# Conditioning units of the second product taken one unit later, their columns after a block's last unit

### What is the reference?

```python
sh1, sc1, gt1, sh2, sc2, gt2 = adaln(c, w_mod[layer], b_mod[layer])   # silu(c) @ w_mod + b_mod, in six parts
...
h_lat = modulate(rmsnorm(x_lat, norm_mlp_pre[layer]), sh2[:, None], sc2[:, None])
x_lat = x_lat + gt2[:, None] * rmsnorm(sq_relu_mlp(h_lat, w_mlp_in[layer], w_mlp_out[layer]),
                                       norm_mlp_post[layer])
```

### What does the change do?

In an odd block, two conditioning units are taken behind the second unit and two behind the third, instead of behind the first and second; the turning to columns comes behind the fourth unit instead of the third. ScalarE splits the next block's third and fourth unit ahead of the copy of the columns, instead of the third ahead of it and the fourth behind it. Nothing is added or left out.

```diff
@@ in GEMM_PE, block_
                     if between is not None and k == after:
                         between()
-                    if late is not None and k < 2:
-                        if k == 0:
+                    if late is not None and k in (1, 2):
+                        if k == 1:
                             pe.wait_ge(folded, blk)
-                        late_rows(late, blk - MLP[1], (2 * k, 2 * k + 1))
-                    if late is not None and k == 2:
+                        late_rows(late, blk - MLP[1], (2 * k - 2, 2 * k - 1))
+                    if late is not None and k == 3:
                         late_columns(late)
@@ in GEMM_ACT, split_and_turn
                 split(grp, slots=(0, 1), late=i + 1)
                 act.wait_ge(ada_unit, ADA_UNITS + 4 * (i + 1))
                 act.activation(rs[:, :, :].rearrange("p a t -> p (a t)"), ps[0], ACT.Copy).then_inc(ada_sb, 1)
-                split(grp, slots=(2,), late=i + 1)
+                split(grp, slots=(2, 3), late=i + 1)
                 act.wait_ge(ada_col, 5 + i + 1)
                 act.activation(coef[:, 2 * KT + NT * i:2 * KT + NT * (i + 1)], ps[1][:, 0:NT], ACT.Copy).then_inc(ada_done, 1)
-                split(grp, slots=(3,), late=i + 1)
```

### What does the profiler show before the change?

The page is one execution under the profiler, slowest core; times in us unless marked ns, Lnnn a source line. Parts: engine busy times, 40 slices in busy tenths (PEclk is TensorE's granted clock), DMA queues, the critical chain, the costliest instruction groups (busy, mean ns, idle before and its releaser), DMA issues.

```text
span 3343.4 us, 54092 instructions
## 1 busy us (share of the span) xinstructions
PE 3163.8 (95%) x22493; PEld 2763.9 (83%) x22493; DVE 2139.8 (64%) x1892; ACT 1434.8 (43%) x1567; POOL 325.9 (10%) x227
## 2 busy tenths in 40 slices
PE   5878799899999999899899999999989999999998
PEld 3545578777888888899798888888989888888888
DVE  7878755855556656879666655656656666566565
ACT  4646543433333334476344434433334443443343
POOL 3989600000000000000000000000000000000000
PEclk7789999899999999999899999999999999999999
DMA  9698875376655565356155555555535555556552
GB/s 295 205 294 252 246 251 182 126 276 237 213 191 188 190 189 189 133 183 207 62 189 188 184 196 188 188 189 185 192 108 177 191 185 196 189 177 203 190 188 89
DMA packets 351056, 643.63 MB, mean 193 GB/s; under 512 B 21599, under 2 KB 50359, under 8 KB 350519
## 3 DMA queue, kind: packets, MB, share of 16 engines
q1 hardware_dynamic: 318400, 578.20, 52.7%
q10 hardware_dynamic: 32503, 63.21, 5.7%
HBM read 637.29 MB, written 4.06 MB: 192 GB/s over the span
## 4 chain that ended last, share of the span: by engine, by line
PE 85%; DVE 5%; DMA 4%; ACT 3%; issue 2%; SPq 1%; POOL 0%; ACTq 0%; DVEq 0%; POOLq 0%
PE acc L492 42%; PE acc L493 26%; PE acc L489 5%; PE acc L490 5%; PE acc L1662 2%; DMA raw<-in_w_mod_dram 1%; ACT u L1917 1%; DMA r_scratch<-rw 1%; DMA tw<-r_scratch 1%; PE acc L1754 1%; ACT w_hi L802 1%; DVE w_lo L1069 1%; PE acc L1737 1%; DVE tmp L1075 1%; DMA xs<-in_x_dram 1%
## 5 line engine op out<-in xcount | busy, mean ns | idle before, releaser
L1069 DVE TENSOR_TENSOR w_lo<-raw,w_hi 128x2048 fp32r<-128x2048 f32 x484 | 1104.9, 2291 | 931.7 <-ACT w_hi L802 929.8
L802 ACT ACTIVATE w_hi<-raw 128x2048 fp32r<-128x2048 f32 x484 | 923.3, 1914 | 1115.0 <-PE acc L493 1079.0
L492 PE MATMUL acc<-hid,w_hi 128*128 128x512 f32 x3776 | 1310.8, 392 | 0.0
L493 PE MATMUL acc<-xin,w_lo 128*128 128x256 f32 x3968 | 1113.3, 281 | 0.0
L493 PE MATMUL acc<-hid,w_lo 128*128 128x256 f32 x3840 | 1073.3, 280 | 0.0
L492 PE MATMUL acc<-xin,w_hi 128*128 128x512 f32 x2496 | 871.5, 393 | 5.6 <-DVE xin L1181 5.6
L492 PEld LDWEIGHTS acc<-hid,w_hi 128*128 128x128 f32 x3776 | 708.8, 188 | 159.7 <-issue 3.4
L493 PEld LDWEIGHTS acc<-xin,w_lo 128*128 128x128 f32 x3968 | 749.1, 189 | 0.0
L493 PEld LDWEIGHTS acc<-hid,w_lo 128*128 128x128 f32 x3840 | 720.8, 188 | 0.1
L492 PEld LDWEIGHTS acc<-xin,w_hi 128*128 128x128 f32 x2496 | 470.7, 189 | 114.0 <-issue 5.9
L489 PE MATMUL acc<-xin,w_hi 128*128 128x256 f32 x1472 | 414.9, 282 | 4.1 <-DVE xin L1183 2.2
(11 more groups left out here) (314 smaller groups left out, 2242.8 us busy)
## 6 DMA issues: line engine op xcount, KB each, us to landing
raw<-in_ffn_w_gate_dram SPq DMA_DIRECT2D x88, 1024.0 KB, 5.2
raw<-in_ffn_w_up_dram SPq DMA_DIRECT2D x88, 1024.0 KB, 5.2
raw<-in_ffn_w_down_dram SPq DMA_DIRECT2D x88, 1024.0 KB, 5.2
raw<-in_w_mlp_in_dram SPq DMA_DIRECT2D x64, 1024.0 KB, 5.3
raw<-in_w_mlp_out_dram SPq DMA_DIRECT2D x64, 1024.0 KB, 5.2
raw<-in_w_mod_dram ACTq DMA_DIRECT2D x60, 1024.0 KB, 9.2
raw<-in_w_mod_dram SPq DMA_DIRECT2D x36, 1024.0 KB, 7.7
raw<-in_s_w_glu_dram SPq DMA_DIRECT2D x32, 1024.0 KB, 5.7
```

The source lines that it names most:

```text
L492: pe.matmul(bank, w_hi[:, slot, w], operand[:, kt, :], start=first, stop=False)
L493: ins = pe.matmul(bank[:, 0:TOK], w_lo[:, slot, w], operand[:, kt, 0:TOK], start=False, stop=last)
L802: act.activation(w_hi[:, slot, :], raw[:, slot, :, :].rearrange("p k n -> p (k n)"), ACT.Copy).then_inc(hi_ready, 1)
L1069: dve.tensor_tensor(w_lo[:, slot, :], raw[:, slot, :, :].rearrange("p k n -> p (k n)"), w_hi[:, slot, :].bitcast(F32), SUB).then_inc(lo_re ...
```

### How fast was the old version?

| | |
|---|---|
| time, median of 3 runs | 3340.2 us |
| time of the profiled execution | 3345.34 us |
| span of the profiled execution | 3343.4 us |
| TensorE matmul busy | 3163.8 us (95%) |
| VectorE busy | 2139.8 us (64%) |
| ScalarE busy | 1434.8 us (43%) |
| TensorE's share of the chain that ended last | 85% |
| mean granted TensorE clock | 0.969 |
| conditioning products inside the blocks | 671.5 to 831.9 us of the span |

### Did it help?

Change in run time: +0.36%.

| | before | changed |
|---|---|---|
| time, median of 6 runs of each | 3339.98 us | 3354.78 us |
| lowest to highest | 3338.56 to 3347.45 us | 3350.88 to 3356.82 us |
| ratio of the changed kernel to before | | 1.0036, 95% interval 1.0026 to 1.0046 |
| span of the profiled execution | 3343.4 us | 3354.8 us |

The changed kernel is slower by 0.36%, about 12 us by the ratio, between 9 and 15 us by its interval; the two medians differ by 14.8 us.

A forecast was written before the change was run, and what follows sets the result against it. The prediction took TensorE to bound the kernel where the change acts; four new waits of 2.7 us less 4.2 us of removed fold waits made about 6.6 us more, 3347 us, in a range of 3339 to 3354 us.

The forecast's parts named there:

- the wait for VectorE's fold: In each of four odd blocks, TensorE's first conditioning product waits 1.04 us for VectorE's fold; the change removes 4.2 us.
- the round trip at the block's end: Columns finished, ScalarE copies them from PSUM, next block starts: a whole unit covered this before, nothing covers it now.
- the landing of the fourth unit's weights: ScalarE's fourth split, ahead of the copy, awaits weights loadable after the second conditioning pair; copy ends at about 11.1 us.
- each wait is some 2.7 us: At each odd block's end TensorE, done with the columns after about 8.4 us, waits some 2.7 us for the copy.
- these two terms: Four times 2.7 us of waiting added, 4.2 us of fold waits removed: about 6.6 us more, 3347 us.
- slower by over 0.3%: Outcome class for the whole kernel's time, given a chance of 0.19; within 0.3% had 0.78, faster 0.03.

### Why the time came out higher than predicted

The main cause of the slowdown is ScalarE's order at the end of the four odd blocks. The copy that lets the next block start stands behind the split of that block's fourth unit (a unit is 512 rows of weights), and that unit's weights come late; TensorE stood idle for the copy four times, 13.2 us in all. With the copy moved ahead of that split, and everything else as changed, the wait shrank to 1.8 us, the clock stayed full, and the kernel took 3340.99 us, 0.9995 times the time of the kernel before beside it (0.9986 to 1.0005).

- That the change removes the wait for VectorE's fold, 4.2 us: right. The wait is on no list of the changed kernel, and it came back (4.2 us in four times) when only the conditioning units were put back to their old places.
- That nothing covers the round trip at the block's end, and that the copy hangs on the landing of the fourth unit's weights: right. TensorE waited for the copy at the end of each of the four blocks, and in the second one the split ahead of it waited for a load until 742.66 us, when the columns had been done since 740.4 us. With the conditioning units taken early again, so that the weights were there in time, the wait was 6.1 us instead of 13.2: the late landing made somewhat over half of it, and the split that stood ahead of the copy most of the rest.
- That each wait is some 2.7 us, worked out from a fourth split that begins 9.0 us behind the start of the second pair of conditioning units: near in two of four. The waits were 2.75, 4.27, 2.52 and 3.64 us, 13.2 instead of 10.8. In the second the last split began 10.7 us behind the start of that pair (731.96 to 742.66 us), not 9.0, as its load landed later. In the fourth, TensorE began the next block 0.8 us behind the end of the copy (852.31 + 0.16 to 853.28 us), where the second wait ended 0.06 us behind it.
- That the sum is these two terms, four waits added and the fold's wait removed, about 6.6 us: this is the step that failed. It had no term for the clock. Behind each wait TensorE ran at half clock for part of the next unit: the first unit of the next block took 7.48, 7.70, 7.48 and 7.94 us up to the split that it releases, against 5.84 us at full clock (853.28 to 861.22 against 850.79 to 856.63 us for the fourth, with and without the fall), 7.2 us more in four. With the waits filled with matmuls that nobody reads, the clock stayed full and the stage gave back 6.6 us.

The sum that holds for the profiled executions is 13.2 - 4.2 + 7.2 = 16.2 us, against 16.4 us by which the stage grew there. The measured ratio, 1.0036 (1.0026 to 1.0046), is about 12 us (9 to 15); runs of the same kernel differ by 6 to 11 us. The forecast of 3347 us had the right side and about half the size. The median, 3354.78 us, is just past the upper end of its range, 3354 us; by the ratio the time is about 3352 us, inside it. That it lies no farther off is owed to the width of the range, as no term of the sum stood for the 7.2 us. The outcome, slower by over 0.3%, had been given a chance of 0.19.

The copy behind two splits is what the Trainium skill, page "PSUM — Partial Sum Buffer", section "Engine vs sequencer instructions", leads one to expect: it says that ScalarE's queue is strictly first in, first out. The trace agrees: the copy, whose columns were ready at 740.4 us, began at 744.47 us, right behind the split ahead of it.

The clock is a case of what the Trainium skill, page "TensorE: Matmul & The Clock Gate", section "HAM oscillation — how this bites in real kernels", tells of a TensorE that waits for a load between pieces of work: it is throttled in the wait and starts the next piece cold. The trace agrees in part. The granted clock was 0.76 to 0.83 in the 10 us behind each wait, and 1.00 where matmuls filled most of it. But the waits that the section draws are about 3 to 5 us, and here two of 2.75 and 2.52 us were enough; and only behind those of 4.27 and 3.64 us did TensorE start slow, while behind the two shorter ones it ran at full clock for some 1.2 us before the fall.

### What carries over to other kernels?

When work moves to the end of a stage, ask what the next stage needs from it and in whose queue that stands: four copies of 0.15 us cost 13.2 us of waiting because the last split stood ahead of each, and moving the copy one place up, with nothing else, left 1.8 us of that and brought the time back to that of before. Put what another engine waits for ahead of what only fills a buffer, in an engine that works in order. And ask of a new wait of a busy TensorE whether it can cost more than its length: here 13.2 us of waits brought another 7.2 us at half clock, which the list of waits and the busy share don't show, only the granted clock and the spacing of the matmuls.

### What did the runs show that was not expected?

The clock fell behind waits that are short beside the nearly unbroken work of some 50 us between them: behind all four of 2.52 to 4.27 us in the changed kernel, and behind three of four of 1.33 to 2.10 us when the columns alone were moved and the conditioning units left in their old places (one of the three waits of 1.33 or 1.34 us passed without). The four waits of 1.04 us before the change, inside a block, those of 0.26 to 1.03 us with the copy moved ahead, and the 0.16, 0.96 and 1.97 us that the filling matmuls left idle cost no clock.

The length of the wait alone does not decide it. Just ahead of the stage, in the MLP's first block, TensorE waits 2.52 to 2.54 us for VectorE in every kernel, and up to there all five programs are the same. Behind that wait the clock fell when the columns alone were moved and when the copy was moved ahead, and held in the kernel before, in the changed one and in the one with the filled waits. The 10 us around it, with the columns alone moved and with the waits filled:

```profile
655.00:665.00 10.00, 9.39 (x45) 8.14 (x46) 7.25 (x5) 6.15 (x4) 0.00 (x0) 0.83 0.61 210
```

```profile
655.00:665.00 10.00, 9.33 (x53) 8.23 (x54) 8.77 (x6) 6.24 (x4) 0.00 (x0) 1.00 0.60 212
```

So the 7.2 us are what the profiled execution paid, and another execution of the same kernel may pay less or more. What decides it was not tried.

The last of the four block ends costs some 0.8 us more than the others in every kernel in which TensorE waited there (1.03 against 0.26 us with the copy ahead, 2.10 against 1.33 us with the columns alone; with the waits filled, TensorE began 0.8 us behind the end of the copy there). The block behind it is the first of a loop, those behind the others are not; that the loop's entry is the reason was only argued.
